# Two RMS norms folded around their products: scale of the token behind the product, weight ahead of it

## The chip, the cores and the metric

One core of one Trainium2 chip runs the kernel. The metric is the device time of one execution in microseconds (us). Names of engines: PE is TensorE, DVE is VectorE, ACT is ScalarE, POOL is GpSimd, SP is SyncE; SBUF and PSUM are the on-chip memories, PSUM in eight banks. Line numbers as L1394 are lines of the kernel before; the changed kernel's lines stand only in the rows of its order.

## The reference, cut

Two transformer-like blocks run one after the other on 512 tokens of width 1024. The change lies in the second one. Its 16 meta tokens and 512 tokens give 528 rows; padding is left out by the kernel.

```python
def rms_norm_2(x, g):
    xf = x.astype(jnp.float32)
    y = xf * lax.rsqrt(jnp.mean(xf * xf, axis=-1, keepdims=True) + EPS)
    return (y * g.astype(jnp.float32)).astype(x.dtype)

def hybrid_mixer(h, w_in, forget_b, ret_norm_g, w_out, valid):
    proj = jnp.einsum('bld,de->ble', h, w_in)
    rq, rk, rv, rg, fq, fk, fv, ff = jnp.split(proj, SPLIT_POINTS, axis=-1)
    ...   # retention of rq, rk, rv, gated by rg: 4 heads
    log_f = jax.nn.log_sigmoid(ff + forget_b)
    ...   # softmax attention of fq, fk, fv, 8 heads, logits + sums of log_f
    return jnp.einsum('ble,ed->bld', jnp.concatenate([o_r, o_f], axis=-1), w_out)

    h = h + hybrid_mixer(rms_norm_2(h, attn_norm_g[layer]), w_in[layer], ...)
    h = h + conv_ffn(rms_norm_2(h, ffn_norm_g[layer]), w_up[layer], ...)
    return rms_norm_2(h, final_norm_g)[:, PREFIX:]
```

`conv_ffn` is a gated feed-forward: up-projection into two halves of 2816, a causal convolution of width 3 and SiLU on one half, their product, down-projection.

## The kernel before, in words

The engines are programmed by hand, each with its own list of instructions, and meet in semaphores (`wait_ge`, `then_inc`). Activations lie transposed: 128 of 1024 features on the partitions (KD = 8 tiles `k`), tokens along the row. A product in fp32 is made of three in a rounded type: both factors are split in a high and a low part, and PE computes w_hi·v_hi + w_lo·v_hi + w_hi·v_lo. For the weights SP loads a chunk into one of two slots, ACT rounds it (`cut_hi`, L2012), POOL subtracts (`cut_lo`, L1849). For the activations ACT makes `a_hi` and DVE or POOL `a_lo`. The 528 tokens are two halves of 264 columns, so that a tile of 128 outputs takes two PSUM banks (`pair(b)` is banks b and b + 1).

**Norm 1.** While the first block's last stage delivers the eight tiles of the residual `res`, ACT squares each (`square2`, L2029) and DVE adds the squares (`add_square`, L2335). PE sums them over the partitions (`rms2_pe`, L1350: L1354, and L1357 for the last tile), ACT turns the sum into the scale of each token, 1/sqrt (`rms2_act`, L919 and L921). DVE multiplies residual, weight and scale to `xc` (`rms2_dve`, L1117), ACT rounds it to `a_hi` (`publish2`, L926), and DVE (L1123) and POOL (L851) make the two halves of `a_lo`. Norm 2, ahead of the feed-forward, is made in the same way; the first chunk of products behind it is `high_first` (L2643, L2653). A third norm ends the kernel.

**Projections.** `slices()` (L1403) is a stream of product slices, one per feature tile `k`; `fill(n)` has PE take the next n. The first chunk makes tiles 0 and 1 together in 16 slices (L1421), high parts first. Each of tiles 2 to 39 has its own slices (`dense`, L1394): eight for tiles 2 to 23 (q, k, v of four pairs of heads, then retention), four for the out-projection. Tile 0 uses banks 0 and 1, tile 1 banks 4 and 5, tile 2 banks 6 and 7, nearly all later ones banks 0 and 1. A tile from the fourth on first waits until DVE has read the tile before out of its bank (`free_dve`). DVE reads tiles in `projected()` (L1152): q and k at L1165 in two halves, v at L1177. Between the first slices stand `forget_rows` (L1375) and `forget_sums` (L1383), the eight columns of the forget gate, whose result goes through ACT (L939 on) and DVE (L1145, L1150: a running sum over tokens) before tile 0 is read.

**The attention loop.** Each pair has ten steps, 40 in all (`N_FOX`). In step n PE does the logits of step n + 2 (`logits`, L1477 and L1479), then `fill` with as many slices as `per_step` says, then the transposed values and `turn_p(n + 1)` (L1509, L1512). DVE in step n: copies the transposed weights (L1259), normalizes step n + 1 (L1201, L1203), takes the maxima of the logits of step n + 2 (L1193, L1195), and in steps 0, 3 and 6 reads a finished tile:

```python
                if n + 2 < N_FOX:
                    maxes(n + 2)
                else:
                    by_sin(0, n + 2 - N_FOX)
                if s in (0, 3, 6) or n == N_FOX - 1:
                    projected()
```

Retention follows with the same stream and the same kind of fixed places (`decayed`, L1231). The feed-forward has three rounds, of 8, 8 and 6 chunk pairs.

## Time and profile before

| what | value |
|---|---|
| median of 3 runs | 2339.38 us (2339.01 to 2342.95) |
| the profiled execution's own time | 2340.33 us |
| its span, first to last instruction | 2338.4 us |
| mean granted TensorE clock | 0.992 |
| PE busy | 2267.0 us (97%) |
| DVE busy | 909.5 us (39%) |
| ACT busy | 886.8 us (38%) |
| POOL busy | 1210.6 us (52%) |
| share of PE in the chain that ended last | 86% |

A granted clock of 1.00 is 2.4 GHz and 0.50 is 1.2 GHz, the two levels of TensorE's clock; a mean between them is a mix of both. Times of the profile start with the span. An engine's idle time is told with the instruction behind it: `[3.75 <-DVE sq L2340]` says that it stood still for 3.75 us ahead of this row and was released by DVE's instruction of line 2340.

### The profile page before, as it was taken

The page shows a single profiled execution, that of the slowest core. Times are in us where ns is not written, and L with a number is a line of the kernel's source. Part 1 is how long each engine was busy: PE and PEld are TensorE (multiplying, and loading weights), DVE is VectorE, ACT ScalarE, POOL GpSimd, SP SyncE. Part 2 cuts the span into 40 slices and gives each one's busy share as a digit, 9 for nine tenths or more (in the row PEclk, how much of TensorE's full clock was granted, in tenths as well). Part 3 has the DMA queues.
Part 4 walks back from the last instruction along what each step waited for, and adds up shares of the span by engine and source line. Part 5 has one row for each costly group of instructions (what it writes and reads, how often), then busy time and mean ns, then how long its engine had stood idle before and what let it go on. Part 6 is the DMA issues. An engine that isn't in the chain of part 4 may idle for free.

```text
span 2338.4 us, 31564 instructions
## 1 busy us (share of the span) xinstructions
PE 2267.0 (97%) x12331; PEld 1840.8 (79%) x12331; DVE 909.5 (39%) x1460; ACT 886.8 (38%) x1250; POOL 1210.6 (52%) x1057
## 2 busy tenths in 40 slices
PE   8999998999999999999999999998999999999998
PEld 6777776688888777777768888876888888889896
DVE  5546654421221422666432122245554335313133
ACT  4344342624223443555362322444333224323233
POOL 3666665544444475888654444445313335545452
PEclk9999999999999999999999999999999999999999
DMA  5222222132222221212323222223211212233321
GB/s 154 73 73 72 73 72 73 63 108 90 90 90 94 85 98 55 64 55 62 93 65 108 90 90 96 95 79 94 76 43 43 67 54 74 91 90 101 96 82 63
DMA packets 237945, 188.94 MB, mean 81 GB/s; under 512 B 9279, under 2 KB 228860, under 8 KB 237708
## 3 DMA queue, kind: packets, MB, share of 16 engines
q1 hardware_dynamic: 235726, 183.78, 25.5%
q10 hardware_dynamic: 2110, 3.66, 0.5%
q8 instruction: 74, 1.21, 0.2%
q14 instruction: 35, 0.29, 0.0%
HBM read 185.30 MB, written 2.10 MB: 80 GB/s over the span
## 4 chain that ended last, share of the span: by engine, by line
PE 86%; POOL 6%; ACT 4%; DVE 2%; issue 2%; DMA 1%; ACTq 0%; SPq 0%; DVEq 0%; POOLq 0%
PE ps L2620 43%; PE ps L2851 11%; PE ps L1394 8%; PE ps L638 4%; PE ps L2643 3%; PE ps L2717 3%; PE ps L2653 2%; POOL w_lo L1849 2%; POOL hdd L423 1%; POOL hdd L421 1%; PE ps L2685 1%; PE ps L1477 1%; PE ps L704 1%; POOL a_lo L1864 1%; ACT w_hi L2012 1%
## 5 line engine op out<-in xcount | busy, mean ns | idle before, releaser
L1849 POOL TENSOR_TENSOR w_lo<-raw,w_hi 128x512 fp32r<-128x512 f32 (+2 forms) x756 | 900.7, 1225 | 896.9 <-ACT w_hi L2012 896.4
L2012 ACT ACTIVATE w_hi<-raw 128x2048 fp32r<-128x2048 f32 (+2 forms) x189 | 328.5, 1739 | 581.8 <-PE ps L2620 373.7
L2620 PE MATMUL ps<-b_hi,w_hi 128*128 128x512 f32 x752 | 295.5, 393 | 2.0 <-POOL w_lo L1849 2.0
L2620 PE MATMUL ps<-b_hi,w_lo 128*128 128x512 f32 x752 | 297.4, 396 | 0.0
L2620 PE MATMUL ps<-b_lo,w_hi 128*128 128x512 f32 x752 | 295.7, 393 | 0.0
L2620 PE MATMUL ps<-a_lo,w_hi 128*128 128x512 f32 (+1 forms) x840 | 273.5, 355 | 0.0
L2620 PE MATMUL ps<-a_hi,w_lo 128*128 128x512 f32 (+1 forms) x840 | 272.9, 354 | 0.0
L2620 PE MATMUL ps<-a_hi,w_hi 128*128 128x512 f32 (+1 forms) x840 | 272.9, 354 | 0.0
L2374 DVE TENSOR_TENSOR b_lo<-hv,b_hi 128x512 fp32r<-128x512 f32 x64 | 70.1, 1095 | 290.9 <-ACT b_hi L2099 290.9
L2620 PEld LDWEIGHTS ps<-b_hi,w_hi 128*128 128x128 f32 x752 | 141.3, 188 | 36.4 <-POOL w_lo L1849 2.4
L2620 PEld LDWEIGHTS ps<-a_hi,w_hi 128*128 128x128 f32 x840 | 149.3, 189 | 24.9
L2620 PEld LDWEIGHTS ps<-a_hi,w_lo 128*128 128x128 f32 x840 | 148.2, 189 | 23.7
L2620 PEld LDWEIGHTS ps<-b_hi,w_lo 128*128 128x128 f32 x752 | 141.0, 188 | 32.8
L2620 PEld LDWEIGHTS ps<-b_lo,w_hi 128*128 128x128 f32 x752 | 141.5, 188 | 32.2
L2620 PEld LDWEIGHTS ps<-a_lo,w_hi 128*128 128x128 f32 x840 | 147.8, 188 | 23.4
L2330 DVE TENSOR_TENSOR res<-res,ps 128x512 f32<-128x512 f32 x72 | 49.5, 687 | 268.3 <-PE ps L2620 246.1
L2851 PE MATMUL ps<-a_hi,w_hi 128*128 128x512 f32 x304 | 129.3, 425 | 2.7 <-DVE xs L2450 1.4
L2851 PE MATMUL ps<-a_lo,w_hi 128*128 128x512 f32 x304 | 120.3, 396 | 0.0
L2851 PE MATMUL ps<-a_hi,w_lo 128*128 128x512 f32 x304 | 120.2, 395 | 0.0
L2643 PE MATMUL ps<-a_hi,w_hi 128*128 128x512 f32 (+1 forms) x232 | 83.5, 377 | 6.3 <-ACT a_hi L2051 3.2
L638 PE MATMUL ps<-b_hi,w_hi 128*128 128x512 f32 x192 | 86.1, 448 | 0.4 <-POOL w_lo L1849 0.4
L2643 PE MATMUL ps<-a_hi,w_lo 128*128 128x512 f32 (+1 forms) x232 | 83.2, 376 | 0.0
(391 smaller groups left out, 4214.0 us busy)
## 6 DMA issues: line engine op xcount, KB each, us to landing
raw<-in_mlp_w_dram SPq DMA_DIRECT2D x128, 512.0 KB, 4.3
raw<-in_w_up_dram SPq DMA_DIRECT2D x44, 512.0 KB, 5.0
raw<-in_ssd_w_in_dram SPq DMA_DIRECT2D x40, 512.0 KB, 4.8
raw<-in_hgrn_w_in_dram SPq DMA_DIRECT2D x48, 256.0 KB, 3.2
raw<-in_w_in_dram SPq DMA_DIRECT2D x24, 512.0 KB, 4.9
raw<-in_ssd_w_out_dram SPq DMA_DIRECT2D x16, 512.0 KB, 4.3
raw<-in_w_down_dram SPq DMA_DIRECT2D x16, 512.0 KB, 4.0
raw<-in_ple_w_gate_dram SPq DMA_DIRECT2D x12, 512.0 KB, 4.0
```

What stands on the lines that cost most here:

```text
L421: nc.gpsimd.tensor_tensor(halves_of(d, m, True), halves_of(d, m, True), halves_of(hq[:], m, True), ALU.mult).then_inc(w_ready, 1)
L638: last = nc.tensor.matmul(bank[b], w, v[:, k, 0:T], start=(k == 0 and first), stop=(k == KD - 1 and end))
L1394: last = nc.tensor.matmul(ps[:, b + s, 0:H2], w[:, k, m * P:(m + 1) * P], v[:, k0 + k, s * H2:(s + 1) * H2], start=(k == 0 and first), sto ...
L1849: last = nc.gpsimd.tensor_tensor(w_lo[:, slot, piece], raw[:, slot, i * q:(i + 1) * q], w_hi[:, slot, piece].bitcast(F32), ALU.subtract)
L2012: nc.scalar.activation(w_hi[:, slot, at:at + n], raw[:, slot, 0:n], ACT.Copy).then_inc(whi_ready, 1)
L2330: nc.vector.tensor_tensor(res[:, m, META:], res[:, m, META:], bank[(tile.n) % 4], ALU.add).then_inc(free_dve, 1)
L2374: nc.vector.tensor_tensor(b_lo[:, k, 0:T], hv[:, k % 4], b_hi[:, k, 0:T].bitcast(F32), ALU.subtract).then_inc(blo_ready, 1)
L2620: last = nc.tensor.matmul(ps[:, b + s, 0:nn], w[:, k, m * P:(m + 1) * P], v[:, k, c0 + s * nn:c0 + (s + 1) * nn], start=(k == 0 and first) ...
L2643: nc.tensor.matmul(ps[:, b + s, 0:nn], w[:, k, m * P:(m + 1) * P], hi[:, k, c0 + s * nn:c0 + (s + 1) * nn], start=(k == 0 and first), stop ...
L2653: last = nc.tensor.matmul(ps[:, b + s, 0:nn], wh[:, k, m * P:(m + 1) * P], lo[:, k, c0 + s * nn:c0 + (s + 1) * nn], start=False, stop=(k = ...
L2717: last = nc.tensor.matmul(bank[b], w[:, k, m * P:(m + 1) * P], v(k), start=(k == 0 and first), stop=(k == kt - 1 and end))
L2851: last = nc.tensor.matmul(bank[t % 2], w[:, k, m * P:(m + 1) * P], v[:, k0 + k, 0:T], start=(k == 0 and begin), stop=(k == kt - 1 and end))
```

## The change

Norm 1 and norm 2 no longer make `xc`, `a_hi` and `a_lo`. As each tile of the residual is done, ACT writes `b_hi` = residual times the norm's weight, rounded (`scaled_hi`), and DVE `b_lo`, what the rounding left (`scaled_lo`). The products take these, and the scale of each token is multiplied in where DVE reads the products from PSUM: from `rs0` in `projected()`, from `lv` in the feed-forward. There ACT's read of one half goes to DVE, and the other half takes two DVE operations instead of one. The names change roles: attention, retention and the feed-forward's hidden values are now split into `a_hi` and `a_lo`. For the forget gate DVE multiplies the eight columns of weights with the norm's weight, and the rows kept in SBUF with the scale. The scale of the third norm stays as it was.

On PE the sums of squares move behind the first four slices (norm 2: behind four `k` of the first chunk). Tiles 0, 1 and 2 get banks 6 and 7, 3 and 4, 6 and 7, so that tile 2 waits until tile 0 is read. The fills ahead of the attention loop are other ones, 32 slices instead of 30; `per_step` and DVE's places are as before.

The diff, cut:

```diff
                         square2(i, k)
+                        if i == 1:
+                            scaled_hi(1, k)
+                if i < 2:
+                    cut_hi(1)
                 sq_at.add(KD)
...
-                own.did(nc.scalar.activation(two(lv[:]), pair(4 if i else 3), ACT.Ln, scale=1.0 / D, bias=lneps[:, 1:2]))
+                own.did(nc.scalar.activation(two(lv[:]), pair((0, 6, 4)[i]), ACT.Ln, scale=1.0 / D, bias=lneps[:, 1:2]))
...
-                nc.scalar.activation(pair(6), two(lv[:]), ACT.Exp, scale=-0.5).then_inc(rstd_ready, 1)
-
-            def publish2():
-                for k in range(KD):
-                    act.wait_ge(xc_ready, pub(1))
-                    nc.scalar.activation(a_hi[:, k, :], xc[:, k, :], ACT.Copy).then_inc(ahi_ready, 1)
-                    pub.add()
-
+                nc.scalar.activation((two(rs0[:]), two(lv[:]), pair(6))[i], two(lv[:]), ACT.Exp,
+                                     scale=-0.5).then_inc(rstd_ready, 1)
...
             rms2_act(0, None)
-            publish2()
-            cut_hi(1)
             b0 = b_at()
...
+            act.wait_ge(rstd_ready, 5)
             act.dma_start(cb[:], const_b[:, :]).then_inc(s_constb, 16)
-            act.wait_ge(ff_rows, 1)
-            nc.scalar.activation(two(fp[:, 0, :]), pair(2), ACT.Copy).then_inc(ff_kept, 1)
```

On DVE, the reads and the two new helpers (`scaled_lo(0, m - 1)` stands in the first block's last loop, behind `add_square(0, m - 1)`):

```diff
-            rms2_dve(0, C_AN)
...
+            pad_rows(0)
...
+            dve.wait_ge(rstd_ready, 5)
+            nc.vector.tensor_tensor(two(fp[:, 0, :]), pair(0), two(rs0[:]), ALU.mult).then_inc(ff_kept, 1)
...
-                src = pair((0, 4, 6)[t] if t < 3 else 6 if t in (20, 22) else 0)
+                src = pair((6, 3, 6)[t] if t < 3 else 6 if t in (20, 22) else 0)
...
-                            ins = nc.vector.tensor_scalar(two(dst), src[rows], 64 ** -0.5 if kind == "q" else 1.0, None,
-                                                          ALU.mult)
+                            ins = nc.vector.scalar_tensor_tensor(out=two(dst), in0=src[rows],
+                                                                 scalar=64 ** -0.5 if kind == "q" else 1.0,
+                                                                 in1=two(rs0[:])[rows], op0=ALU.mult, op1=ALU.mult)
...
-                        ins = nc.vector.tensor_scalar(two(dst), src, 1.0, None, ALU.mult)
+                        ins = nc.vector.tensor_tensor(two(dst), src, two(rs0[:]), ALU.mult)
...
+            add_square(1, KD - 2)
+            for k in range(KD):
+                scaled_lo(1, k)
+            dve.wait_ge(rstd_ready, 6)
...
+                    own.did(nc.vector.tensor_tensor(hv[:, j % 4], lv[:, META:], bank[2 + 4 * (j % 2)], ALU.mult))
+                    own.wait()
                     dve.wait_ge(acc_act, base + (j + 1))
-                    dve.wait_ge(blo_ready, b_at(-3))
-                    nc.vector.tensor_tensor(hv[:, j % 4], acc[:], bank[2 + 4 * (j % 2)], ALU.mult).then_inc(free_dve, 1)
+                    nc.vector.tensor_tensor(hv[:, j % 4], hv[:, j % 4], acc[:], ALU.mult).then_inc(free_dve, 1)
...
+            def scaled_hi(i, k):
+
+                nc.scalar.activation(b_hi[:, k, :], res[:, k, :], ACT.Identity, scale=col1((C_AN, C_FN)[i], k)).then_inc(g_hi, 1)
...
+            def scaled_lo(i, k):
+
+                dve.wait_ge(g_hi, i * KD + k + 1)
+                nc.vector.scalar_tensor_tensor(out=b_lo[:, k, :], in0=res[:, k, :], scalar=col1((C_AN, C_FN)[i], k),
+                                               in1=b_hi[:, k, :].bitcast(F32), op0=ALU.mult,
+                                               op1=ALU.subtract).then_inc(g_lo, 1)
```

On PE:

```diff
                 last.then_inc(sq_used, KD)
                 sq_at.add(KD)
...
+                pe.wait_ge(ff_pad, 1 + KD)
+                pe.wait_ge(xc_ready, 7 * KD)
+                pe.wait_ge(rstd_ready, 5)
...
+                    pe.wait_ge(g_hi if n < KD else g_lo, k + 1)
                     for m in range(2):
-                        for w, v in ((wh, a_hi), (wl, a_hi)) if n < KD else ((wh, a_lo),):
+                        for w, v in ((wh, b_hi), (wl, b_hi)) if n < KD else ((wh, b_lo),):
...
-                                last = nc.tensor.matmul(ps[:, 4 * m + s, 0:H2], w[:, k, m * P:(m + 1) * P],
+                                last = nc.tensor.matmul(ps[:, (6, 3)[m] + s, 0:H2], w[:, k, m * P:(m + 1) * P],
...
-                    if t >= 3:
-                        pe.wait_ge(free_dve, FD0 + (t - (t > 20) if t > 3 else 1))
+                    if t == 2:
+                        pe.wait_ge(free_dve, FD0 + 1)
+                    elif t == 3:
+                        pe.wait_ge(fl_ready, 1)
+                    else:
+                        pe.wait_ge(free_dve, FD0 + (t - (t > 20)))
...
-                    yield from dense(t, t // 2 % 2, KD, 256, t % 2, (0, 4, 6)[t] if t < 3 else 6 if t in (20, 22) else 0,
-                                     a_hi, a_lo)
+                    yield from dense(t, t // 2 % 2, KD, 256, t % 2, 6 if t in (2, 20, 22) else 0, b_hi, b_lo)
...
                 last.then_inc(r_var, 1)

             fill(4)
+            rms2_pe(0)
+            fill(3)
             forget_rows()
             fill(3)
             forget_sums()
-            fill(9)
+            fill(6)
...
             pe.wait_ge(s_constb, 16)
-            fill(4)
-            pe.wait_ge(fl_ready, 1)
+            fill(8)
             logits(0)
             logits(1)
-            fill(4)
+            fill(3)
             turn_v(0)
-            fill(6)
+            fill(5)
             turn_p(0)
             per_step = (2, 3, 3, 2, 3, 3, 2, 2, 2, 2)
...
-            rms2_pe(1)
...
+            def ffn(nt, first=False):
...
+                    if j == 1:
+                        pe.wait_ge(free_dve, fd(-1))
+                        pe.wait_ge(rstd_ready, 6)
+                    chunk_mm(j % 2, KD, 256, (b_hi, b_lo), (fa, fd), geo=((b, 12, 258, 2), (b + 2, META, T, 1)),
+                             far=mark if j == 0 else None, scaled=(KD, lambda: rms2_pe(1)) if first and j == 0 else None)
...
+            ffn(8, first=True)
+            ffn(8)
...
+            def scaled_first(where, wh, wl, hi, lo, at, between):
+
+                for n in range(2 * KD):
+                    k = n % KD
+                    if n == 4:
+                        between()
+                    pe.wait_ge(g_hi if n < KD else g_lo, at + k + 1)
```

How the order of the work changes, at three places. **PE, norm 1** (L1354 and L1335 are the sums of squares, L1421 and here L1394 the slices of the first chunk; a row's waits stand behind it). Before:

```order
L1354 MATMUL ps<-sq,consts 128x264 [waits squares_summed,free_act]
L1354 MATMUL ps<-sq,consts 128x264
L1357 MATMUL ps<-sq,consts 128x264 [waits ln_sq]
L1357 MATMUL ps<-sq,consts 128x264
L1421 MATMUL ps<-a_hi,w_hi 128x264 [waits wlo_ready,ahi_ready,free_dve,free_act]
L1421 MATMUL ps<-a_hi,w_hi 128x264
```

Now:

```order
L1394 MATMUL ps<-b_hi,w_hi 128x264 x2
L1394 MATMUL ps<-b_hi,w_lo 128x264 x2
L1335 MATMUL ps<-sq,consts 128x264 [waits squares_summed]
L1335 MATMUL ps<-sq,consts 128x264
L1338 MATMUL ps<-sq,consts 128x264 [waits ln_sq]
L1338 MATMUL ps<-sq,consts 128x264
L1394 MATMUL ps<-b_hi,w_hi 128x264 [waits scaled_hi]
```

The sums stand four slices later, and the slices ahead of them wait for `scaled_hi` in place of `ahi_ready`.

**PE, the attention loop, steps 3 and 4 of the first pair** (L1477 and L1479, now L1453 and L1455, are the logits, L1394, now L1372, a slice, L1509 and L1512, now L1485 and L1488, `turn_p`). Before, at the start of step 3 and then of step 4:

```order
L1509 MATMUL ps<-consts,fp 128x128 [waits f_pts,f_pts0,f_pn]
L1509 MATMUL ps<-consts,fp 128x128 x2
L1512 MATMUL ps<-consts,fp 128x128
L1477 MATMUL ps<-xc 128x144 [waits f_exp]
L1479 MATMUL ps<-cb,consts 128x128
L1394 MATMUL ps<-a_hi,w_hi 128x264 x2
L1394 MATMUL ps<-a_hi,w_lo 128x264 x2
L1394 MATMUL ps<-a_lo,w_hi 128x264 x2
```

```order
L1509 MATMUL ps<-consts,fp 128x128 [waits f_pts,f_pts0,f_pn]
L1509 MATMUL ps<-consts,fp 128x128
L1512 MATMUL ps<-consts,fp 128x128
L1477 MATMUL ps<-xc 128x272 [waits f_exp]
L1479 MATMUL ps<-cb,consts 128x128
L1394 MATMUL ps<-a_hi,w_hi 128x264 [waits free_dve]
L1394 MATMUL ps<-a_hi,w_hi 128x264
L1394 MATMUL ps<-a_hi,w_lo 128x264 x2
```

Now, at the start of step 3:

```order
L1485 MATMUL ps<-consts,fp 128x128 [waits f_pts,f_pts0,f_pn]
L1485 MATMUL ps<-consts,fp 128x128 x2
L1488 MATMUL ps<-consts,fp 128x128
L1453 MATMUL ps<-xc 128x144 [waits f_exp]
L1455 MATMUL ps<-cb,consts 128x128
L1372 MATMUL ps<-b_hi,w_hi 128x264 [waits free_dve]
L1372 MATMUL ps<-b_hi,w_hi 128x264
L1372 MATMUL ps<-b_hi,w_lo 128x264 x2
L1372 MATMUL ps<-b_lo,w_hi 128x264 x2
```

The wait for `free_dve`, which opens the next tile, has moved from step 4's slices to step 3's, right behind the logits of step 5.

**DVE, step 3 of the first pair, now** (before it is the same list, with a TENSOR_SCALAR of `ps` alone at the end):

```order
L1166 TENSOR_REDUCE fm<-ps 128x1 [waits f_log]
L1168 TENSOR_SCALAR fm<-fm 128x1 [waits dve_own]
L1232 COPY fpt<-ps 128x384 [waits f_av,f_pt]
L1174 RECIPROCAL fm<-fm 128x1 [waits f_exp]
L1176 TENSOR_SCALAR fp<-fp,fm 128x272 [waits dve_own]
L1166 TENSOR_REDUCE fm<-ps 128x1 [waits f_log]
L1168 TENSOR_SCALAR fm<-fm 128x1 [waits dve_own]
L1137 SCALAR_TENSOR_TENSOR xc<-ps,rs 64x528 [waits tile_done]
```

The read of the finished tile (L1137) still stands behind the maxima of the logits (L1166, which waits for them in `f_log`); what moved is PE's end of that tile.

## Rows read from the trace of the kernel before

**Rows 1.** The page, part 1: busy us (share of the span) xinstructions, by engine.
```profile
PE 2267.0 (97%) x12331; PEld 1840.8 (79%) x12331; DVE 909.5 (39%) x1460; ACT 886.8 (38%) x1250; POOL 1210.6 (52%) x1057
```

**Rows 2.** Waits of TensorE: engine line <- releaser: us in total, times, longest.
```profile
PE ps L1354 <- DVE sq L2340: 6.6, 3, 3.7
...
PE ps L1394 <- DVE xc L1165: 3.2, 3, 1.1
```

**Rows 3.** By window: length, busy (count) of PE, PEld, DVE, ACT, POOL; clock, DMA share, GB/s.
```profile
1584.63:1618.40 33.77, 33.73 (x144) 26.95 (x144) 16.59 (x19) 14.39 (x20) 16.99 (x15) 1.00 0.35 94
1660.00:1906.00 246.00, 238.10 (x1783) 206.68 (x1782) 102.86 (x257) 72.86 (x169) 66.07 (x51) 0.99 0.17 49
1960.35:2084.37 124.02, 124.02 (x698) 108.11 (x698) 35.19 (x39) 37.32 (x37) 67.70 (x52) 1.00 0.34 100
```

**Rows 4.** Timeline, PE, norm 1: start us, us, engine, line, operation, count [idle before].
```profile
1628.27 0.78 PE L1421 MATMUL ps<-a_hi,w_hi 128*128 128x264 f32 x2 [3.07 <-ACT a_hi L926]
...
1639.56 1.06 PE L1383 MATMUL ps<-fp,pick 128*8 128x264 f32 x4
...
1645.51 0.41 PE L1394 MATMUL ps<-a_hi,w_hi 128*128 128x264 f32 x2
```

**Rows 5.** Timelines of POOL and of DVE, norm 1.
```profile
1614.87 5.93 POOL L1849 TENSOR_TENSOR w_lo<-raw,w_hi 128x512 fp32r<-128x512 f32 x4 [2.69 <-ACT w_hi L2012]
...
1645.97 2.85 DVE L1165 TENSOR_SCALAR xc<-ps 64x528 f32<-64x528 f32 x4
```

**Rows 6.** Timeline, PE, norm 2.
```profile
1942.17 1.16 PE L1354 MATMUL ps<-sq,consts 128*128 128x264 f32 x4 [1.42 <-DVE sq L2340]
...
1947.28 0.77 PE L2643 MATMUL ps<-a_hi,w_hi 128*128 128x258 f32 x2 [3.07 <-ACT a_hi L926]
...
1950.73 0.40 PE L2643 MATMUL ps<-a_hi,w_hi 128*128 128x258 f32 x2
...
1952.62 0.40 PE L2643 MATMUL ps<-a_hi,w_hi 128*128 128x258 f32 x2
...
1956.41 3.94 PE L2653 MATMUL ps<-a_lo,w_hi 128*128 128x258 f32 x24
1960.18 0.40 PE L2620 MATMUL ps<-a_hi,w_hi 128*128 128x258 f32 x2
```

**Rows 7.** Timelines of PE and of DVE, attention loop, step 3 of pair 0.
```profile
1672.14 0.49 PE L1394 MATMUL ps<-a_hi,w_hi 128*128 128x264 f32 x2
...
1673.23 0.15 DVE L1195 TENSOR_SCALAR fm<-fm 128x1 f32<-128x1 f32 x1
1673.89 1.42 DVE L1165 TENSOR_SCALAR xc<-ps 64x528 f32<-64x528 f32 x2 [0.51 <-PE ps L1394]
```

**Rows 8.** Timelines of PE and of DVE, first and last of twelve boundaries in the loop.
```profile
1661.45 0.48 PE L1394 MATMUL ps<-a_hi,w_hi 128*128 128x264 f32 x2
...
1662.49 0.15 DVE L1195 TENSOR_SCALAR fm<-fm 128x1 f32<-128x1 f32 x1
...
1789.61 0.51 PE L1394 MATMUL ps<-a_hi,w_hi 128*128 128x264 f32 x2
...
1790.37 0.14 DVE L1195 TENSOR_SCALAR fm<-fm 16x1 f32<-16x1 f32 x1
```

**Rows 9.** Timelines of PE and of DVE, retention, first place.
```profile
1812.61 0.51 PE L1394 MATMUL ps<-a_hi,w_hi 128*128 128x264 f32 x2
...
1812.72 0.42 DVE L1231 TENSOR_TENSOR rsm<-ps,cb 128x256 f32<-128x256 f32 x1 [1.15 <-PE ps L1589]
```

**Rows 10.** Timeline, PE, two idle times elsewhere; windows behind them, columns as in rows 3.
```profile
423.74 4.97 PE L2685 MATMUL ps<-sq,consts 128*128 128x512 f32 x7 [2.55 <-ACT sq L2078]
...
435.69 0.47 PE L2643 MATMUL ps<-a_hi,w_hi 128*128 128x512 f32 x1 [2.25 <-ACT a_hi L2051]
...
424.80:428.20 3.40, 3.40 (x6) 1.34 (x5) 1.41 (x3) 1.60 (x3) 1.99 (x2) 0.50 0.07 14
435.70:441.00 5.30, 5.30 (x23) 4.32 (x24) 5.30 (x9) 5.30 (x9) 0.15 (x1) 1.00 0.02 3
```

More of the change, by code:

```diff
@@ L530, in hgrn_act @@
                 act.wait_ge(on_ready, h * 2 + 2)
-                own.did(nc.scalar.activation(sp1[:, 0:1], ho[:, 0:1], ACT.Copy))
+                own.did(nc.scalar.activation(carried[:, 7:8], ho[:, 0:1], ACT.Copy))
                 nc.scalar.activation(a_hi[:, h, 0:T], ho[:], ACT.Copy).then_inc(bhi_ready, 1)
@@ L600, in hgrn_dve @@
                         dve.wait_ge(sc_read, h * NS + i)
[L602 removed]
+                        nc.vector.tensor_copy(carried[:, i:i + 1], ones[:, 0:1])
                     scores(i)
@@ L869, in ret_lo @@
                     pool.wait_ge(bhi_ready, b_at(1))
-                    nc.gpsimd.tensor_tensor(b_lo[:, 2 * i + e, :], ro[e][:], b_hi[:, 2 * i + e, :].bitcast(F32),
+                    nc.gpsimd.tensor_tensor(a_lo[:, 2 * i + e, :], ro[e][:], a_hi[:, 2 * i + e, :].bitcast(F32),
                                             ALU.subtract).then_inc(blo_ready, 1)
@@ L894, in ffn @@
                     pool.wait_ge(bhi_ready, b_at(1))
-                    nc.gpsimd.tensor_tensor(b_lo[:, j, 0:T], hv[:, j % 4], b_hi[:, j, 0:T].bitcast(F32),
+                    nc.gpsimd.tensor_tensor(a_lo[:, j, 0:T], hv[:, j % 4], a_hi[:, j, 0:T].bitcast(F32),
                                             ALU.subtract).then_inc(blo_ready, 1)
@@ L906, in block2_pool, with block2_act @@
             ffn(6, True)
-        def block2_act(act, chunk, tile, fa, own, pub, b_at, sq_at, cut_hi, square2):
+        def block2_act(act, chunk, tile, fa, own, pub, b_at, sq_at, cut_hi, square2, scaled_hi):
             def rms2_act(i, before, done=0):
@@ L1006, in block2_act @@
                     act.wait_ge(f_om, u + 1)
-                    nc.scalar.activation(b_hi[:, 4 + u, META:], bank[7], ACT.Copy)
-                    nc.scalar.activation(b_hi[:, 4 + u, 0:META], om[:], ACT.Copy).then_inc(bhi_ready, 1)
+                    nc.scalar.activation(a_hi[:, 4 + u, META:], bank[7], ACT.Copy)
+                    nc.scalar.activation(a_hi[:, 4 + u, 0:META], om[:], ACT.Copy).then_inc(bhi_ready, 1)
                     b_at.add()
@@ L1045, in ret_hi @@
                     act.wait_ge(r_on, 4 * i + 2 * (e + 1))
-                    nc.scalar.activation(b_hi[:, 2 * i + e, :], ro[e][:], ACT.Copy).then_inc(bhi_ready, 1)
+                    nc.scalar.activation(a_hi[:, 2 * i + e, :], ro[e][:], ACT.Copy).then_inc(bhi_ready, 1)
                     b_at.add()
@@ L1092, in ffn @@
                     act.wait_ge(free_dve, g0 + (j + 1))
-                    nc.scalar.activation(b_hi[:, j, 0:T], hv[:, j % 4], ACT.Copy).then_inc(bhi_ready, 1)
+                    nc.scalar.activation(a_hi[:, j, 0:T], hv[:, j % 4], ACT.Copy).then_inc(bhi_ready, 1)
                     b_at.add()
@@ L1337, in ffn @@
                         add_square(2, m - 1)
-            with turns(dve, 2, {tile: 24, fd: 16, own.at: 16, b_at: 8}) as r:
+            with turns(dve, 2, {tile: 24, fd: 16, own.at: 24, b_at: 8}) as r:
                 ffn(8, r * 8, r * 8)
@@ L1448, in slices @@
                     pe.wait_ge(free_dve, FD0 + (t if t < 29 else t - 1))
-                    yield from dense(t, t // 4 % 2, 4, 512, t % 4, 0 if t < 28 else 2 * (t % 2), b_hi, b_lo,
+                    yield from dense(t, t // 4 % 2, 4, 512, t % 4, 0 if t < 28 else 4 if t == 39 else 2 * (t % 2), a_hi, a_lo,
                                      4 if t < 32 else 0)
@@ L2303, in _ @@
             ple_act(squared)
-            block2_act(act, chunk, tile, fa, own, pub, b_at, sq_at, cut_hi, square2)
+            block2_act(act, chunk, tile, fa, own, pub, b_at, sq_at, cut_hi, square2, scaled_hi)
         @block.vector
@@ L2568, in _ @@
             ln_dve(3)
+            dve.wait_ge(s_ff, 32)
+            for k in range(KD):
+                nc.vector.tensor_scalar(wff[:, k, :], wff[:, k, :], col1(C_AN, k), None, ALU.mult).then_inc(ff_pad, 1)
             ple_dve(1, FA_PLE[1])
-            block2_dve(dve, tile, fd, own, pub, b_at, add_square)
+            block2_dve(dve, tile, fd, own, pub, b_at, add_square, scaled_lo)
         @block.tensor
@@ L2634, in chunk_mm @@
                 chunk.add()
+            def scaled_first(where, wh, wl, hi, lo, at, between):
[4 more added lines that the diff above has]
+                    pe.wait_ge(g_hi if n < KD else g_lo, at + k + 1)
+                    for m, (b, c0, nn, hs, _) in enumerate(where):
+                        for w, v in ((wh, hi), (wl, hi)) if n < KD else ((wh, lo),):
+                            for s in range(hs):
+                                last = nc.tensor.matmul(ps[:, b + s, 0:nn], w[:, k, m * P:(m + 1) * P],
+                                                        v[:, k, c0 + s * nn:c0 + (s + 1) * nn],
+                                                        start=(n == 0 and w is wh), stop=(n == 2 * KD - 1))
+                        if n == 2 * KD - 1:
+                            last.then_inc(tile_done, 1)
             def high_first(where, wh, wl, hi, lo, hi_from, lo_from, dve_from):
```

126 lines of the change are left out of this document (47 added, 79 removed).

## The prediction

> **What bounds the kernel now.** I began with the busy times: TensorE works 97% of the span [rows 1], so only two things can move the end: products that are added or taken away, and TensorE's idle time. The change leaves the number of products of the projections and of the feed-forward as it is, so I went to the list of TensorE's waits. Two of its lines lie in the code that is touched: the sums of squares of three norms waited 6.6 us for DVE, and the projection products 3.2 us for DVE's read of a q or k tile [rows 2]. The table by stage then shows that the gate stage ahead of norm 1 has TensorE full and DVE half idle, and that the attention and retention stretch (1660 to 1906 us) leaves TensorE idle for 7.9 us of 246 [rows 3]. Last I read, as timelines, the three places where the change alters who waits for whom: norm 1 [rows 4, 5], norm 2 [rows 6], and one boundary between two projection tiles in the attention loop [rows 7].
>
> **Norm 1.** Before, TensorE stands still for 3.7 us until the last square is summed (the longest wait of its line), does the sums, and stands still again for 3.07 us until the first a_hi exists [rows 2, 4]. With the change its first products need only b_hi, which ACT makes tile by tile, and the weights' low part. That part is cut by POOL, which ends at 1614.87 + 5.93 = 1620.8 [rows 5]. So the start moves from 1628.27 to 1620.9, and the second idle time is gone. From there the work is, at full clock and 0.245 us per pair of 264-column products (eight groups of two times 258 or once 512 columns take 1.89 [rows 6], 0.242 when scaled to 264): 8 x 4 pairs and 8 x 2 pairs, 11.75; forget rows, 16 products, 1.95; the sums of squares, eight products in a slower type, 2.05 (1.16 for the first four, with the end of their pipeline [rows 6]); forget sums, 0.98 to the next product [rows 4]. That is 16.7 us, to 1637.6.
>
> Here a wait is added. Tile 2 now uses tile 0's banks and may start only when DVE has read tile 0, and DVE reads it behind the forget chain. From the start of the forget sums (1639.56, some 0.98 long) to the end of the read of tile 0 (1645.97 and half of 2.85) it was 6.85 us behind their end [rows 4, 5]; no instruction of that chain gets shorter. In the new order the sums end 6 x 0.49 us before the chunk does, at 1634.7, so tile 0 is free at 1641.6 and TensorE idles 4.0 us. Tile 2 still starts 3.9 us earlier than before (1645.51). From its start to the loop's first slices (1661.45 [rows 8]) were 15.9 us: 14 slices of three pairs, 10.3, and 5.6 for small pieces and short waits for DVE. Of these I count 1.5 as waits that go, because more slices now lie between DVE's reads and their readers (bounds 0 and 1.5). Together **-5.5 us**. Against that stand two idle times, 2.5 and 4.0 us. I take a clock fall for the second and half a one for the first, at 1.6 us each (below): +2.4. Norm 1 comes to **-3.1**, between -5.5 (no fall) and -0.7 (two, and no such waits).
>
> The new DVE operation b_lo = residual x weight - b_hi has no row of its own. The nearest below is a read of a tile by DVE, 0.71 us (2.85 for four), the nearest above POOL's own subtraction of this width, 1.5 us (5.93 for four) [rows 5]; eight of them are at most 12 us, in a stage where DVE was busy for 16.6 of 33.8 us [rows 3], and their readers come 8 slices later. I take 0. If DVE became late there, the price would be bounded by the one operation after the last residual, 1.5 us.
>
> **Norm 2.** From the last product (1942.17 - 1.42) to the next ordinary one it took 19.4 us, to 1960.18: idle 1.42, sums, idle 3.07, and a first stretch at half speed, where the eight groups from 1947.28 to 1950.73 took 3.45 us; the eight behind them took 1.89 [rows 6]. After: the same 32 groups at 0.236 (7.55), the sums (2.05), the low products (1956.41 to 1960.18, 3.77): 13.4. **-6.0**. The last residual is ready when four of eight k are through, so nothing waits there; if it did, the 3.07 is the bound.
>
> **Feed-forward.** The read of one half with the norm's scale moves from ACT to DVE, which also multiplies the other half once more: 16 operations of some 0.7 us in a round of 124.0 us in which DVE is busy for 35.2 [rows 3]. TensorE is busy for all of such a round and stays the bound; only at the end of the last round the chain is one such operation longer: **+0.7** (0 to 1.5).
>
> **The attention loop.** This is the large term. TensorE runs projection slices between attention pieces, 8 slices to a tile, and DVE reads finished tiles at fixed places, in steps 0, 3 and 6 of each ten. Before, 30 slices ran ahead of the loop; now 32 do. The slices per step are the same. So each tile ends a step earlier, and the next one, which uses the same bank, begins in step 0, 3 or 6 itself, right behind the logits. But DVE reads the finished tile only after it has taken the maxima of those very logits. At step 3 before, the fill starts at 1672.14, DVE ends the maxima at 1673.23 + 0.15, and reads the tile from 1673.89, 0.1 us behind the products that it waits for [rows 7]. In the new order the read can start at 1673.38, takes 1.42 and is seen 0.1 us later: at 1674.9. The fill wants to start at 1672.14: TensorE stands still for 2.76 us. The same sum for the twelve boundaries gives 2.00 (first), 2.76, 2.42, 2.89, 2.77, 2.23, 2.89, 2.77, 2.42, 2.89, 2.06 and 1.71 (last) (the first and the last are in [rows 8]): 29.8, and 0.9 at the loop's last step. The 3.2 us of waits for such reads [rows 2] go. **+27.5**; I take 24 to 30, since DVE can be a little ahead once TensorE has stood.
>
> **Retention.** It inherits the two slices: tiles that ended just before DVE's read now end a piece earlier, and the next begins while DVE still has the decay product to do. In the first such place the fill starts at 1812.61, the decay runs from 1812.72 for 0.42 [rows 9], the read takes 0.71: 1.3 us. Ten places, of 0.2 to 1.6 us each, sum to **+10.4**. These are less sure, because some of DVE's reads may be early enough: 5 to 12.
>
> **The clock.** An idle time of 2.55 us was followed by products at granted clock 0.50, the lower of the two levels, and one of 2.25 us by products at 1.00 [rows 10]. What a fall costs is read at norm 2: 3.45 - 1.89 = 1.6 us [rows 6]. The twelve stalls lie between 1.7 and 2.9 us, on both sides of these two rows. Six of them are above 2.55 and two between (2.42 each), of which I take one; that is seven falls: **+11.2**, bounds 0 and 19 (all twelve). The Trainium skill, TensorE: Matmul & The Clock Gate, section "A second HAM failure mode: psum-queue depth-cycling", describes a kernel in which TensorE idles a little between groups of products as it cycles through PSUM, often enough for the clock to oscillate between half and full, and speaks of a "re-throttle/re-warm cost paid between bursts". By that every stall would pay, and the sum would be the third rival's; the 2.25 us row speaks against it for the short ones.
>
> **The sum**: -3.1 - 6.0 + 0.7 + 27.5 + 10.4 + 11.2 = +40.7. The profiled execution took 2340.33 us, 0.95 above the median of 2339.38 us; on the median it gives 2380 us.
>
> **The rivals.**
> 1. The same stalls, but the clock stays up in them, as behind the idle time of 2.25 us [rows 10]. Then 11.2 goes: 2369. For it: products come between the stalls all the time. Against it: 2.55 us was enough once.
> 2. Faster. The price of the loop and of retention (27.5, 10.4, 11.2) vanishes if DVE has read each tile before TensorE asks for the bank. The point that decides is whether the read of a finished tile comes before the logits of its step are out; only the norms and the feed-forward are left, -8.4: 2331. For it: DVE is idle more than half of the stretch [rows 3], and the tile is complete early enough. Against it: DVE takes its instructions in their order, and the maxima stand ahead of the read.
> 3. The clock falls at each of the twelve, and at four stalls of retention of over 1.2 us: 16 x 1.6 = 25.6 in place of 11.2: 2394. For it: at norm 1 both idle times were followed by a low clock. Against it: the 2.25 us row.
> 4. The change does not do at norm 1 what it says: DVE's b_lo delays the residual, or tile 0's read comes so late that the 5.5 us are given back. Then 2383 to 2386, inside the range.
>
> **How the numbers follow.** A difference of 0.2%, 4.7 us, is about what a measurement of this kernel can tell from none. Forecast with five to nine falls: 0.54; rival 1: 0.17; rival 3: 0.10; rival 4: 0.05; stalls half as large with the gains whole (2350 to 2356): 0.04; rival 2: 0.07; stalls of some 9 us in all, that just eat the gains: 0.03. Faster is rival 2, no change the last case, slower the rest, 0.90. The range runs from the first rival with its stalls at their lower bounds (24 and 5 in place of 27.5 and 10.4, hence 2360) to the third (2394), with 1 and 3 us more for the bounds at norm 1 and behind the last round: 2359 to 2397. It leaves out the cases of 0.04, 0.07 and 0.03 and a little at either end.
>
> **What would show it.** In the waits of the changed kernel: projection products waiting for DVE's read of q, k, v tiles about twelve times in the loop, 25 to 30 us in all, and some 10 us in retention; a wait of about 4 us ahead of tile 2; no wait of 3.07 us in either norm. In the timeline of step 3: the products of the next tile start right behind DVE's read, not behind the logits. In the windows: TensorE's idle time from the loop's start to the end of retention up from 8 to about 45 us, granted clock under 0.97. If those boundaries show waits under 1 us, the argument on the order is wrong; if they show 2 to 3 us at full clock, it is rival 1.

## The result and the profile after

The changed kernel took a median of 2378.53 us (four runs, 2376.94 to 2381.65) against 2341.0 us before (four runs, 2339.01 to 2342.95): a ratio of 1.0161, 95% interval 1.0148 to 1.0174. The profiled execution took 2376.94 us, its span is 2375.1 us, 36.7 us longer than before.

The page's first part, beside [rows 1]:

```profile
PE 2278.3 (96%) x12331; PEld 1853.5 (78%) x12331; DVE 928.5 (39%) x1505; ACT 873.5 (37%) x1227; POOL 1204.6 (51%) x1049
```

TensorE does the same 12331 products and is busy for 11.3 us more: products ran longer at a lower clock. The other 25 us of the 36.7 are idle time. Its waits (engine, line, releaser: us in total, times, longest), beside [rows 2]:

```profile
PE ps L1372 <- DVE xc L1137: 17.9, 7, 3.8
PE ps L1372 <- DVE xc L1150: 7.7, 5, 2.6
PE ps L1372 <- DVE fv L1150: 7.0, 3, 2.7
...
PE ps L1372 <- DVE gates L1150: 3.6, 3, 1.5
...
PE ps L1372 <- DVE res L1155: 3.3, 4, 1.3
...
PE ps L1394 <- POOL w_lo L1828: 3.2, 1, 3.2
...
PE ps L1335 <- DVE sq L2331: 1.4, 1, 1.4
```

L1372 are now the projection slices, L1137 and L1150 DVE's reads of q and k and of v tiles. What was 3.2 us in [rows 2] is 17.9. For v and the first tiles of retention it is 14.7, where the kernel before had 1.9. The old waits of the two norms are gone; the only one left on L1335 is the third norm's.

**Step 3 of the first pair**, PE and DVE, beside [rows 7]:

```profile
1672.43 0.38 PE L1455 MATMUL ps<-cb,consts 128*128 128x128 f32 x2
1675.20 0.51 PE L1372 MATMUL ps<-b_hi,w_hi 128*128 128x264 f32 x2 [2.39 <-DVE xc L1137]
...
1673.66 0.15 DVE L1168 TENSOR_SCALAR fm<-fm 128x1 f32<-128x1 f32 x1
1673.73 1.41 DVE L1137 SCALAR_TENSOR_TENSOR xc<-ps,rs 64x528 f32<-64x528 f32 x2
```

The last logits start at 1672.43. The next tile's first product starts only at 1675.20, released by DVE's read, which ran from 1673.73 for 1.41 us, directly behind the maxima (1673.66). TensorE stood still for 2.39 us.

**Norm 1**, PE, beside [rows 4]:

```profile
1620.43 0.78 PE L1394 MATMUL ps<-b_hi,w_hi 128*128 128x264 f32 x2 [3.17 <-POOL w_lo L1828]
...
1625.70 1.05 PE L1335 MATMUL ps<-sq,consts 128*128 128x264 f32 x4
...
1642.48 0.48 PE L1372 MATMUL ps<-b_hi,w_hi 128*128 128x264 f32 x2 [3.75 <-DVE xc L1137]
...
1658.90 1.06 PE L1453 MATMUL ps<-xc 128*128 128x400 f32 x4
```

The first products start as POOL's cut of the weights ends; the 3.07 us ahead of the first a_hi are gone; the 3.75 us ahead of tile 2 are new.

**Norm 2**, PE, beside [rows 6]:

```profile
1983.50 0.41 PE L1372 MATMUL ps<-a_lo,w_hi 128*128 128x264 f32 x2
1983.74 0.40 PE L2646 MATMUL ps<-b_hi,w_hi 128*128 128x258 f32 x2
...
1987.52 1.05 PE L1335 MATMUL ps<-sq,consts 128*128 128x264 f32 x4
...
1993.08 3.94 PE L2646 MATMUL ps<-b_lo,w_hi 128*128 128x258 f32 x24
1996.86 0.40 PE L2617 MATMUL ps<-b_hi,w_hi 128*128 128x258 f32 x2
```

No idle time is left: from the last product of the out-projection to the first ordinary one of the feed-forward it takes 13.1 us (1983.74 to 1996.86) in place of 19.4.

**The stretch from the loop's first slices to norm 2**, by window (columns as in [rows 3]), of the kernel before and then of the changed one:

```profile
1661.45:1940.75 279.30, 271.40 (x2053) 239.92 (x2051) 117.88 (x275) 85.64 (x182) 83.64 (x64) 0.99 0.18 52
```

```profile
1660.18:1983.74 323.56, 284.18 (x2038) 250.04 (x2039) 114.91 (x275) 89.92 (x189) 83.75 (x64) 0.95 0.16 45
```

It grew by 44.3 us. Idle time went from 7.9 us (279.30 - 271.40) to 39.4 (323.56 - 284.18), and busy time from 271.4 to 284.2, at a mean granted clock of 0.95.

So the span's 36.7 us are: the stretch, +44.3; norm 2, -6.3; norm 1 from the last gate product to the loop's first slices, -0.2 (43.1 before, 42.9 now); the first block, -1.1, which the change does not touch ahead of its last loop and which moves as much between executions of one kernel (1.0 us between the two profiles of the changed one, experiment 8); the feed-forward up to the sums of the third norm, 362.6 us both times.

### The profile page after: what moved, and what is told of

Read it like the earlier page. It is cut to its first block, busy times and chain, and to the rows that moved or that the text cites. A ratio compares the mean times of both kernels' runs of the same rounds, so it can differ in the third digit from the quotient of the medians.

```text
span 2375.1 us, 31497 instructions
## 1 busy us (share of the span) xinstructions
PE 2278.3 (96%) x12331; PEld 1853.5 (78%) x12331; DVE 928.5 (39%) x1505; ACT 873.5 (37%) x1227; POOL 1204.6 (51%) x1049
## 4 chain that ended last, share of the span: by engine, by line
PE 85%; POOL 6%; ACT 4%; DVE 3%; issue 2%; DMA 0%; ACTq 0%; DVEq 0%; SPq 0%; POOLq 0%
PE ps L2617 43%; PE ps L2867 11%; PE ps L1372 8%; PE ps L639 4%; PE ps L2733 2%; PE ps L2659 2%; POOL w_lo L1828 2%; POOL hdd L424 1%; POOL hdd L422 1%; PE ps L2701 1%; PE ps L2669 1%; PE ps L705 1%; POOL a_lo L1843 1%; ACT w_hi L1991 1%; PE ps L1453 1%
## 5 line engine op out<-in xcount | busy, mean ns | idle before, releaser
L2617 PE MATMUL ps<-b_hi,w_hi 128*128 128x512 f32 (+1 forms) x1080 | 360.6, 359 | 2.0 <-POOL w_lo L1828 2.0
L2617 PE MATMUL ps<-b_hi,w_lo 128*128 128x512 f32 (+1 forms) x1080 | 362.5, 361 | 0.0
L2617 PE MATMUL ps<-b_lo,w_hi 128*128 128x512 f32 (+1 forms) x1080 | 360.8, 359 | 0.0
L2617 PEld LDWEIGHTS ps<-b_hi,w_hi 128*128 128x128 f32 x1080 | 193.7, 189 | 36.9 <-POOL w_lo L1828 2.5
L2617 PE MATMUL ps<-a_hi,w_lo 128*128 128x512 f32 x560 | 221.5, 395 | 0.0
L2617 PE MATMUL ps<-a_lo,w_hi 128*128 128x512 f32 x560 | 220.2, 393 | 0.0
L2617 PE MATMUL ps<-a_hi,w_hi 128*128 128x512 f32 x560 | 220.1, 393 | 0.1
L2617 PEld LDWEIGHTS ps<-b_hi,w_lo 128*128 128x128 f32 x1080 | 192.1, 189 | 31.9
L2867 PE MATMUL ps<-a_hi,w_hi 128*128 128x512 f32 x304 | 129.2, 425 | 2.7 <-DVE xs L2444 1.4
L2867 PE MATMUL ps<-a_hi,w_lo 128*128 128x512 f32 x304 | 120.1, 395 | 0.0
L2867 PE MATMUL ps<-a_lo,w_hi 128*128 128x512 f32 x304 | 119.9, 394 | 0.0
L1372 PE MATMUL ps<-b_hi,w_hi 128*128 128x264 f32 x352 | 82.7, 318 | 36.6 <-DVE xc L1137 17.9
L1372 PEld LDWEIGHTS ps<-b_hi,w_hi 128*128 128x128 f32 x352 | 59.1, 204 | 43.5 <-issue 25.4
L639 PE MATMUL ps<-b_hi,w_hi 128*128 128x512 f32 x192 | 86.0, 448 | 0.4 <-POOL w_lo L1828 0.4
```

Source lines behind the costliest of these rows:

```text
L639: last = nc.tensor.matmul(bank[b], w, v[:, k, 0:T], start=(k == 0 and first), stop=(k == KD - 1 and end))
L1372: last = nc.tensor.matmul(ps[:, b + s, 0:H2], w[:, k, m * P:(m + 1) * P], v[:, k0 + k, s * H2:(s + 1) * H2], start=(k == 0 and first), sto ...
L2617: last = nc.tensor.matmul(ps[:, b + s, 0:nn], w[:, k, m * P:(m + 1) * P], v[:, k, c0 + s * nn:c0 + (s + 1) * nn], start=(k == 0 and first) ...
L2867: last = nc.tensor.matmul(bank[t % 2], w[:, k, m * P:(m + 1) * P], v[:, k0 + k, 0:T], start=(k == 0 and begin), stop=(k == kt - 1 and end))
```

## Experiments

The theory is the prediction's: the tiles end one step ahead of DVE's read, so TensorE asks for the bank while DVE still waits for that step's logits. The first rival: DVE's reads cost more since they multiply by the scale, and DVE has b_lo to make, so DVE is late wherever its reads stand.

**1. The old number of slices in the changed kernel.**

```diff
             turn_v(0)
-            fill(5)
+            fill(3)
             turn_p(0)
```

> The changed kernel with 30 slices ahead of the attention loop, as in the kernel before, in place of 32 (two slices fewer ahead of the first turn_p); all else stays changed. Theory (the tiles end one step ahead of DVE's read): the twelve waits in the loop, 27 us, and most of the 10 us in retention go, and with them the falls of the clock: 2332 to 2337 us, 4 to 9 under the kernel before. Rival (the new DVE operations, which multiply by the scale, make DVE late): the waits stay, 2365 to 2379 us.

Measured: 2330.94 us, ratio to before 0.9957 (0.994 to 0.9973), so 47.6 us under the changed kernel and 1 us under the range expected. Its waits:

```profile
PE ps L1372 <- DVE xc L1137: 7.0, 4, 3.8
...
PE ps L1372 <- DVE xc L1150: 1.9, 3, 0.9
```

The 7.0 us are the 3.75 ahead of tile 2 and the same three short waits as before; from the start of the loop to norm 2 the granted clock is 1.00 throughout. The rival falls: all of DVE's new operations are still there, and its read of a q or k tile takes 1.41 us in the changed kernel against 1.42 in [rows 7]. The change's own gain is what is left: some 10 us.

**2. The new number of slices in the kernel before.**

```diff
             turn_v(0)
-            fill(6)
+            fill(8)
             turn_p(0)
```

> The kernel before with 32 slices ahead of the loop in place of 30; nothing else. Theory: the misalignment alone costs what it cost in the changed kernel, 27 us of waits in the loop less 3.5 that go, 7 more in retention and some 14 us of low clock: 2380 to 2390 us. Rival (the new DVE operations are the cause): no change, 2338 to 2344 us.

Measured: 2388.32 us, ratio 1.02 (1.0183 to 1.0217): 46.8 us for two slices of lead, with no other edit. The waits are those of the changed kernel, with DVE's old operations:

```profile
PE ps L1394 <- DVE xc L1165: 14.2, 6, 2.5
PE ps L1394 <- DVE xc L1177: 7.7, 5, 2.6
PE ps L1394 <- DVE fv L1177: 7.0, 3, 2.7
```

14.2 is 17.9 without tile 2's 3.75; 7.7 and 7.0 are equal to the changed kernel's. One and two together show that the loss in the loop and in retention comes from the lead, and not from DVE's new operations.

**3. DVE reads the tile at the end of the step in which it ends.**

```diff
+            projected()
             for n in range(N_FOX):
...
-                if s in (0, 3, 6) or n == N_FOX - 1:
+                if s in (2, 5, 9):
                     projected()
```

(The first line stands behind `normed(0)`.)

> The changed kernel, 32 slices ahead as it is, but DVE reads the finished tiles at the end of steps 2, 5 and 9 in place of steps 0, 3 and 6 (and one tile ahead of the loop), so that each read stands behind the maxima of the step in which the tile ends. Theory: in the loop a q or k tile then costs a wait of 0.5 to 1 us in place of 2.4, a v tile none or 0.3; the falls of the clock there go; retention is as in the changed kernel: 2344 to 2354 us. Rival (DVE's operations are too slow, wherever they stand): over 2365 us.

Measured: 2342.03 us, ratio 1.0005 (0.9996 to 1.0015), 2 us under the range expected. At the boundary of step 3:

```profile
1669.68 0.15 DVE L1168 TENSOR_SCALAR fm<-fm 128x1 f32<-128x1 f32 x1
1670.21 1.42 DVE L1137 SCALAR_TENSOR_TENSOR xc<-ps,rs 64x528 f32<-64x528 f32 x2 [0.38 <-PE ps L1373]
...
1671.69 0.51 PE L1373 MATMUL ps<-b_hi,w_hi 128*128 128x264 f32 x2 [0.61 <-DVE xc L1137]
```

The read starts at 1670.21 as the tile ends, and TensorE waits 0.61 us for it; over the loop the waits for q and k are three, of 0.6 to 0.7 us, and for v none; 0.89 us remain at the loop's last step. With the lead as it is, the place of the read in DVE's order decides. Retention's waits, whose places were not moved, are still there, and with the clock's falls there they are most of the 11 us by which this kernel stands behind the first one.

**4. 31 slices,** in the changed kernel.

```diff
             turn_v(0)
-            fill(5)
+            fill(4)
             turn_p(0)
```

> The changed kernel with 31 slices ahead of the loop, between the 32 of the change and the 30 of the kernel before. Theory (what counts is when PE asks for the bank against DVE's maxima): in steps 0, 3 and 6 PE runs one slice more, 0.73 us, before it asks, and the waits shrink by about that: 1.6 to 2.0 us each, some 20 us in the loop in place of 27, with fewer falls of the clock: 2358 to 2372 us. Rival (any tile that ends inside a step costs the same): 2376 to 2380 us.

Measured: 2362.1 us, ratio 1.0081 (1.006 to 1.0103). PE at step 3 and at step 6:

```profile
1669.90 0.49 PE L1372 MATMUL ps<-b_hi,w_hi 128*128 128x264 f32 x2
...
1672.53 0.52 PE L1372 MATMUL ps<-b_hi,w_hi 128*128 128x264 f32 x2 [1.66 <-DVE xc L1137]
...
1685.10 0.52 PE L1372 MATMUL ps<-b_hi,w_hi 128*128 128x264 f32 x2 [1.61 <-DVE xc L1137]
```

Here one slice runs from 1669.90, and then the wait is 1.66 us, 0.73 less than the 2.39 above: one slice. The twelve waits are 18.4 us in all (0.80 to 1.96 each) against 27.1 (1.52 to 2.69) with 32. The length of the wait is the distance between TensorE's request and the end of DVE's read, as the working had it. The low clock followed five of the twelve.

**5. Tile 2 out of tile 0's banks,** on the kernel of experiment 1.

```diff
                     if t == 2:
-                        pe.wait_ge(free_dve, FD0 + 1)
-                    elif t == 3:
                         pe.wait_ge(fl_ready, 1)
+                    elif t == 3:
+                        pe.wait_ge(free_dve, FD0 + 3)
...
-                    yield from dense(t, t // 2 % 2, KD, 256, t % 2, 6 if t in (2, 20, 22) else 0, b_hi, b_lo)
+                    yield from dense(t, t // 2 % 2, KD, 256, t % 2, 6 if t in (20, 22) else 0, b_hi, b_lo)
...
-                src = pair((6, 3, 6)[t] if t < 3 else 6 if t in (20, 22) else 0)
+                src = pair((6, 3, 0)[t] if t < 3 else 6 if t in (20, 22) else 0)
...
             projected()
             projected()
+            projected()
             maxes(0)
             maxes(1)
-            projected()
```

> The kernel with 30 slices ahead, and tile 2 in banks 0 and 1, which the forget rows leave early, in place of tile 0's banks; DVE reads tile 2 ahead of the first two maxima and tile 3 waits for that read. Theory: the wait of 3.75 us ahead of tile 2 goes, with the low clock behind it (some 1.6 us): 4 to 6 us under the kernel with 30 slices alone. Rival (the wait only moves on, to the logits that need tile 1's read and the row of sums): under 1.5 us gained.

Measured: 2323.43 us, ratio 0.992 (0.9903 to 0.9936), 7.5 under experiment 1 by the medians. PE around the start of tile 2:

```profile
1637.29 2.50 PE L1394 MATMUL ps<-b_lo,w_hi 128*128 128x264 f32 x19
1639.63 0.41 PE L1372 MATMUL ps<-b_hi,w_hi 128*128 128x264 f32 x2
```

Tile 2 follows the chunk without a gap. From the last gate product to the logits of step 2 it takes 34.9 us against 40.2 in experiment 1: 5.3 us, the 3.75 of the wait and 1.6 for the low clock that had followed it. The medians are 1.5 us further apart than the range expected; the 2 us that the trace does not show are less than the spread of either kernel's runs (3.9 and 3.5 us).

**6. High parts first.** On the kernel of experiment 5; the first chunk's slices in the order w_hi x b_hi for seven k, w_lo x b_hi, the eighth k, w_hi x b_lo.

```diff
-                pe.wait_ge(wlo_ready, chunk(3))
+                pe.wait_ge(whi_ready, chunk(1))
...
+                steps = ([(k, ((wh, b_hi),)) for k in range(KD - 1)] + [(k, ((wl, b_hi),)) for k in range(KD - 1)]
+                         + [(KD - 1, ((wh, b_hi), (wl, b_hi)))] + [(k, ((wh, b_lo),)) for k in range(KD)])
+                for n, (k, parts) in enumerate(steps):
...
+                    if n == KD - 1:
+                        pe.wait_ge(wlo_ready, chunk(3))
...
-            fill(4)
+            fill(10)
             rms2_pe(0)
-            fill(3)
+            fill(4)
             forget_rows()
```

> The kernel of tile 2 in banks 0 and 1, and the first chunk in another order: w_hi x b_hi for k 0 to 6 first, which need only ACT's rounding of the weights, then w_lo x b_hi, then k 7, then w_hi x b_lo; the sums of squares stand behind the tenth of these 23 slices. Theory (the first idle time of 3.17 us is the wait for POOL's w_lo, and costs a fall of the clock too): it shrinks under 0.5 us, no low clock behind it, 4 to 5 us gained: 2317 to 2321 us. Rival (the last residual, b_hi of k 7 and the forget chain keep the pace): under 1.5 us gained.

Measured: 2319.48 us, ratio 0.99 (0.9884 to 0.9917): 4 us under experiment 5, the fastest kernel of this study, 59 us under the change and 1% under the kernel before. PE at the start of norm 1, the last gate product and the first of the chunk:

```profile
1615.96 0.39 PE L2739 MATMUL ps<-a_lo,w_hi 128*128 128x512 f32 x1
1616.20 1.49 PE L1401 MATMUL ps<-b_hi,w_hi 128*128 128x264 f32 x11
```

The products run on without a pause, and no low clock is left around norm 1. From the last gate product to the logits of step 2: 30.0 us, 4.9 less than in experiment 5, against 3.17 of idle time; the rest is the low clock's price.

**7. b_lo behind the last residual,** on the kernel of experiment 5.

```diff
                         add_square(0, m - 1)
-                        scaled_lo(0, m - 1)
                 if i:
-                    scaled_lo(0, KD - 1)
+                    for m in range(KD):
+                        scaled_lo(0, m)
```

> The kernel of tile 2 in banks 0 and 1, but DVE makes all eight b_lo of norm 1 behind the last residual in place of one behind each. Theory (DVE's b_lo beside POOL's cut of the weights slows that cut from 5.93 to 6.4 us, and PE's start hangs on it): the cut takes 5.9 to 6.0 us again, the first idle time is 2.5 us in place of 3.17. Rival (the cut's duration has nothing to do with b_lo): 3.1 to 3.2 us as it is. The time itself moves by under 1 us either way.

Measured: 2322.9 us, ratio 0.9918 (0.9902 to 0.9935). POOL's cut and PE's first products of the chunk, with b_lo between the residuals (experiment 5) and behind them:

```profile
1614.63 6.39 POOL L1828 TENSOR_TENSOR w_lo<-raw,w_hi 128x512 fp32r<-128x512 f32 x4 [2.67 <-ACT w_hi L1991]
...
1621.27 0.48 PE L1394 MATMUL ps<-b_hi,w_hi 128*128 128x264 f32 x2 [3.17 <-POOL w_lo L1828]
```

```profile
1612.81 5.92 POOL L1828 TENSOR_TENSOR w_lo<-raw,w_hi 128x512 fp32r<-128x512 f32 x4 [2.67 <-ACT w_hi L1991]
...
1618.98 0.78 PE L1394 MATMUL ps<-b_hi,w_hi 128*128 128x264 f32 x2 [2.70 <-POOL w_lo L1828]
```

The cut takes 5.92 us again, as in [rows 5], instead of 6.39, and the idle time goes from 3.17 to 2.70. So b_lo did cost time in the change, through POOL: half a microsecond of idle time. The whole moved by 0.5 us, less than the runs of either kernel spread.

**8. The changed kernel once more.** No edit.

> The changed kernel once more, for a second look at which of the same twelve waits are followed by the low clock. Theory of the prediction (the length decides, between 2.25 and 2.55 us): the low clock follows the same waits as in the first profile. Rival (the length does not decide, since a wait of 2.39 us had none behind it in the changed kernel and one of 2.38 us had in the kernel with 32 slices ahead): the waits are the same to 0.1 us, but the low clock follows others of them, five to seven of twelve.

Measured: 2379.36 us in one run. The twelve waits are the same to 0.01 or 0.02 us. PE at three boundaries in a row, of the first profile and then of this one, with the windows behind the first two of them:

```profile
1764.20 0.51 PE L1372 MATMUL ps<-b_hi,w_hi 128*128 128x264 f32 x2 [2.40 <-DVE xc L1137]
...
1777.28 0.78 PE L1372 MATMUL ps<-b_hi,w_hi 128*128 128x264 f32 x2 [2.33 <-DVE xc L1137]
...
1794.46 0.81 PE L1372 MATMUL ps<-b_hi,w_hi 128*128 128x264 f32 x2 [2.60 <-DVE xc L1150]
...
1764.20:1767.40 3.20, 3.20 (x33) 2.89 (x34) 0.00 (x0) 0.00 (x0) 0.00 (x0) 1.00 0.00 0
1777.28:1780.40 3.12, 3.12 (x14) 3.00 (x14) 0.00 (x0) 0.68 (x1) 2.36 (x2) 0.51 0.02 5
```

```profile
1766.02 0.81 PE L1372 MATMUL ps<-b_hi,w_hi 128*128 128x264 f32 x2 [2.40 <-DVE xc L1137]
...
1780.55 0.48 PE L1372 MATMUL ps<-b_hi,w_hi 128*128 128x264 f32 x2 [2.33 <-DVE xc L1137]
...
1796.34 0.59 PE L1372 MATMUL ps<-b_hi,w_hi 128*128 128x264 f32 x2 [2.60 <-DVE xc L1150]
...
1766.02:1769.20 3.18, 3.18 (x14) 2.94 (x16) 0.00 (x0) 0.00 (x0) 0.00 (x0) 0.50 0.00 0
1780.55:1783.70 3.15, 3.15 (x26) 2.92 (x27) 1.14 (x3) 0.95 (x2) 2.39 (x2) 1.00 0.02 5
```

Behind the wait of 2.40 us the clock is 1.00 in one profile and 0.50 in the other; behind the wait of 2.33 us it is the other way round. In the first profile the low clock followed the waits of 2.31, 2.60, 2.69, 2.33, 2.60 and 1.52 us; in this one those of 2.31, 2.60, 2.24, 2.69, 2.40, 2.60 and 1.53. Experiment 2's kernel has the same twelve waits, and there the low clock followed seven of them, and not the one of 1.53. The same pieces between the same boundaries take 13.08 and 14.53 us, 17.18 and 15.79: a fall costs 1.4 us, in whichever it is. The length of the wait alone does not decide.

## Why the prediction was right, point by point

The forecast was 2380 us, the time is 2378.5. Its mechanism, the order of DVE's instructions against the new lead, is shown by experiments 1 to 4 from both sides. The terms came out as follows.

- **Norm 2**, -6.0: measured -6.3.
- **Norm 1**, -3.1: measured -0.2 on the clock of the trace, with two slices (1.5 us) more done, so -1.7. The new wait ahead of tile 2 was 4.0 in the working and is 3.75. The step that was mis-sized is "I take a clock fall for the second and half a one for the first": both idle times were followed by the low clock (1619.9 to 1623.3 and 1643.9 to 1647.2). The first idle time is also 3.17 us, not 2.5: **b_lo**, taken as 0, made POOL's cut slower, which is 0.5 of it (experiment 7).
- **The attention loop**, +27.5: the twelve idle times are 27.1 us in all by the profile, which counts from the modelled end of the last logits. Counted as in the working, from 0.14 us behind the start of the last logits (there the slices followed before), they are 29.3 us, where the working had 29.8: at step 3 it is 1675.20 - 1672.43 - 0.14 = 2.63 for 2.76, and none is off by more than 0.15. With 0.9 at the last step, as forecast, and without the 3.5 us of short waits of before, +26.7.
- **Retention**, +10.4: the ten waits sum to 10.3 us (two of them, 2.5 together, were released by ACT, not by DVE's read), but the kernel before had waits of 3.1 us in this stretch, which had to be taken off and were not. It is +7.2.
- **The clock**, +11.2: six falls in the loop, where seven were taken, at 1.4 us each (experiment 8), and two long ones in retention (1845 to 1852 and 1862 to 1869), which were not foreseen. The pieces from the wait at either of these to the next wait took 14.9 and 15.5 us, and 12.5 and 12.4 in experiment 2, where the clock was up: 2.5 and 3.1 us. The one fall of the kernel before (1882 to 1886) has to be taken off: its piece, from 1872.16 to 1903.63, took 31.5 us, and 29.9 in experiment 1, so 1.5. That leaves about +12.5. The number was near, and the rule behind it wrong: "on both sides of these two rows" supposed that the length of the wait decides. The loop had 8.4 us of it, and retention, where none was foreseen, the rest.
- **Feed-forward**, +0.7: nothing can be seen, 362.6 us both times.
- **Two slips of the working** that change nothing here: the forget rows are 32 products in the trace of before and not 16, in 1.99 us, close to the 1.95 taken; and by its own bounds for norm 1 (2.4 us lower) and the last round (0.7) the range would begin at 2357, not at 2359.

Loop, retention and clock together give 46.4; the trace has 45.8 for them (44.3, and 1.5 for the two slices done earlier). Retention came out 3 us lower than forecast, the clock and norm 1 each over 1 us higher: that the sum is so near is partly luck, because these cancel. By the medians of all runs the change cost 37.5 us, where 40.7 was forecast. Of the rivals, the first (no fall of the clock) and the second (DVE ahead of the request) are refuted by the changed kernel's own profile, the third (a fall at each wait) by its six falls of twelve. The fourth was right in that b_lo delays something: POOL, not DVE, came late, by half a microsecond. The Trainium skill's rule on cycling through PSUM (TensorE: Matmul & The Clock Gate, section "A second HAM failure mode: psum-queue depth-cycling") names the cost rightly as one paid between bursts of products; the profiles show it behind about half of the waits, not behind each.

## What to carry to other kernels

Where one engine's stream is cut into pieces and another engine reads its results at fixed places in its own order, the lead of the stream is part of the schedule: two slices more ahead of a loop cost here 47 us, more than four times what the change itself gains. After a change that moves work ahead of such a loop, look at each request for a buffer and ask what the reader must do first, in its own order; then restore the alignment or move the read. A second look at what the first idle time waits for can pay again: products that needed only the weights' high part were there all the time.
